# Two decoder layers in one block: counted waits instead of a barrier and a hardware loop

## What was changed

All code is in one block, and each engine's code stands twice, once for each layer, in Python; the hardware loop over layers and `clear_all` are gone. A table PER_LAYER says by how much each semaphore grows in one layer, and every wait adds that (`past`); chunks and outputs are counted on through both layers (`Numbers`), so a result's PSUM bank is its number modulo 2 (also that of the small gate rows). xH, xL and what shared memory with them exist twice, and the layers alternate between the two places.

- **Start.** SP issues the identity, the tokens in two loads (features 0 to 511, then 512 to 1023), the gains and the first four weight chunks, and only then the other constants. DVE's copy of block k is followed by `x_low` of block k-1; ACT does `x_high` of block k as soon as it is copied, and the high parts of chunks 0 and 1 after the second and third.
- **First chunks.** `stats` of the first norm stands inside chunk 1, after its block 1. ACT makes the high part of chunk 2 before the norm factor.
- **`low_chunk`** works in two halves. It is used for the first four chunks of a layer and the ten of `ple`.
- **Layer's end.** In `ple`, ACT's `x_high` (or the last norm's square), DVE's `x_low` and POOL's `add_square` of the next norm follow each block's new h. ACT and POOL also split chunks 0 and 1 of the next layer there, and SP loads the next gains before the loads of `ple`.
- **Last norm.** Its squares are added by POOL during `ple`, no longer by DVE behind it.

The core of the diff, with indentation cut and the counted waits (`past(...) +`) left out except where they are the point:

```diff
-def clear_all():
-    nc.all_engine_barrier()
...
-    nc.sync.sem_clear(range(min(numbers), max(numbers) + 1))
-    nc.all_engine_barrier()
+def past(sem):
+    return now.layer * per_layer[sem.num]
...
+def start_sp(sp):
+    sp.dma_start(consts_in[:, 0, :], c["ident"]).then_inc(s.mask_in, 16)
+    prompt = a["x_prompt"].rearrange("a (i p) d -> p (a i) d", p=P)
+    sp.dma_start(io_tok[:, 0:PT, 0:D // 2], prompt[:, :, 0:D // 2]).then_inc(s.io_in, 16)
+    sp.dma_start(io_tok[0:NS, PT, :], a["x_sample"].rearrange("b t d -> (b t) d")).then_inc(s.io_in, 16)
+    sp.dma_start(io_tok[:, 0:PT, D // 2:D], prompt[:, :, D // 2:D]).then_inc(s.io_in2, 16)
...
+def start_dve(dve):
...
+    for k in range(KD):
+        dve.wait_ge(s.io_turned, 5 * (k + 1))
+        dve.tensor_copy(h[:, k, 0:SEQ], M[:, 2 * (k % 2), :]).then_inc(s.io_copied, 1)
+        dve.tensor_copy(h[:, k, SEQ:T], M[:, 2 * (k % 2) + 1, 0:NS]).then_inc(s.io_copied, 1)
+        if k == 0:
+            dve.wait_ge(s.gain_in, 16 * 3)
+        else:
+            x_low(dve, 0, k - 1, gains[:, 0, :])
+    x_low(dve, 0, KD - 1, gains[:, 0, :])
...
+def start_act(act):
+    act.wait_ge(s.gain_in, 16 * 3)
+    for k in range(KD):
+        act.wait_ge(s.io_copied, 2 * (k + 1))
+        x_high(act, 0, k, sq0, gains[:, 0, :])
+        if k in (1, 2):
+            high_chunk(act, CHUNK["gla"] + k - 1)
+    act.wait_ge(s.const_in, 16 * CONSTS)
+def start_pool(pool):
+    for n in range(SPLIT):
+        low_chunk(pool, n)
+    for k in range(1, KD):
+        add_square(pool, 0, k, sq0)
+    pool.wait_ge(s.const_in, 16 * CONSTS)
...
 def low_chunk(pool, n, kb=KD):
     pool.wait_ge(s.wh_split, n + 1)
-    pool.tensor_tensor(wL[n % SPLIT][:, 0:kb, :], raw[n % RAW][:, 0:kb, :], wH[n % SPLIT][:, 0:kb, :].bitcast(F32),
-                       ALU.subtract).then_inc(s.wl_split, 1)
+    for part in (slice(0, kb // 2), slice(kb // 2, kb)):
+        turned = pool.tensor_tensor(wL[n % SPLIT][:, part, :], raw[n % RAW][:, part, :],
+                                    wH[n % SPLIT][:, part, :].bitcast(F32), ALU.subtract)
+    turned.then_inc(s.wl_split, 1)
...
-with nc.Fori(0, DEPTH) as layer:
+def engines_of(layer):
...
+        if not last:
+            now.next(lambda: load_gains(layer + 1))
...
+        def next_square(k):
+            now.next(lambda: add_square(pool, 0, k, sq0))
         for n in range(10):
             low_chunk(pool, CHUNK["ple"] + n)
+            if n >= 5:
+                next_square(n - 4)
+        for n in range(2):
+            if not last:
+                now.next(lambda: low_chunk(pool, CHUNK["gla"] + n))
+            next_square(6 + n)
...
             if 4 <= at < 2 + KD:
                 high_chunk(act, base + at)
             m = at - 4
+            if m == KD - 2 and not last:
+                now.next(lambda: high_chunk(act, CHUNK["gla"]))
             if m >= 0:
                 act.wait_ge(s.e_lin, m + 1)
                 act.activation(e_g[:, m % 2, :], e_g[:, m % 2, :], ACT.Sigmoid).then_inc(s.e_sig, 1)
+                if m == KD - 1 and not last:
+                    now.next(lambda: high_chunk(act, CHUNK["gla"] + 1))
+                act.wait_ge(s.h_ple, m + 1)
+                if last:
+                    now.next(lambda: final_square(act, m))
+                else:
+                    if m == 0:
+                        act.wait_ge(s.gain_in, 2 * 16 * 3)
+                    now.next(lambda: x_high(act, 0, m, sq0, gains[:, 0, :]))
...
+        if not last and m:
+            now.next(lambda: x_low(dve, 0, m - 1, gains[:, 0, :]))
...
+def stats_between(k):
+    if k == 2:
...
+        stats(pe, 0, sq0)
-panel_chunk(pe, 0, 0, xH, xL, before=x_there(pe, 0))
-stats(pe, 0, sq0)
-panel_chunk(pe, 1, 1, xH, xL)
+panel_chunk(pe, n, out, xH, xL, before=x_there(pe, 0))
+panel_chunk(pe, n + 1, out + 1, xH, xL, before=stats_between)
```

More of the change, by code:

```diff
@@ L150, in program @@
         r_es = fixed.put("r_es", [HEADS, NS])
-        gains = fixed.put("gains", [P, 3, KD])
+        gains = Alternate([fixed.put(f"gains{i}", [P, 3, KD]) for i in range(2)])
         gfin = fixed.put("gfin", [P, KD])
@@ L497, in w_count @@
             slot = slot_chunk % RAW
-            more = 48 if slot == CHUNK["small"] % RAW and slot_chunk >= CHUNK["small"] else 0
+            smalls = [CHUNK.of_first["small"] + layer * CHUNK.per_layer for layer in range(DEPTH)]
+            more = 48 * sum(slot == n % RAW and slot_chunk >= n for n in smalls)
             return 16 * (slot_chunk // RAW + 1) + more + 16 * (per // RAW) * i
@@ new lines, in layer_pool @@
+            def layer_pool(pool):
+                for n in range(SPLIT, 4):
+                    low_chunk(pool, CHUNK["gla"] + n)
+                low_loop(pool, "gla", 12, lambda j: KD, first=1)
+                low_loop(pool, "small", 1, lambda j: KD, per=1)
+                for name in ("ml", "df", "merge0"):
+                    both_loop(pool, name)
+                queries_apart(pool)
+                for name in ("merge1", "merge2"):
+                    both_loop(pool, name)
+                low_loop(pool, "out", 8, lambda j: KD)
+                low_loop(pool, "ffn", 2 * KF, lambda j: KD)
+                low_loop(pool, "down", 4 * KD, lambda j: DOWN_K[j % 4][1], per=8)
+                def next_square(k):
+                    now.next(lambda: add_square(pool, 0, k, sq0))
+                for n in range(10):
+                    low_chunk(pool, CHUNK["ple"] + n)
+                    if n >= 5:
[4 more added lines that the diff above has]
+                    next_square(6 + n)
@@ L2202, in _ @@
             @block.scalar
             def _(act):
+                now.layer = 0
                 step = Steps(act, s.act_step)
[L2205 to L2208 removed]
+                start_act(act)
+                for now.layer in range(DEPTH):
+                    layers[now.layer][2](act, step)
@@ L2209, in _ @@
+                now.layer = DEPTH
                 norm_factor(act, step, 0)
+            @block.tensor
+            def _(pe):
+                now.layer = 0
+                start_pe(pe)
+                for now.layer in range(DEPTH):
+                    layers[now.layer][3](pe)
+                now.layer = DEPTH
+                final_pe(pe)
             @block.vector
             def _(dve):
-                for k in range(1, KD):
-                    add_square(dve, 0, k, sq0)
-                dve.wait_ge(s.r_ready, 1)
@@ L2247 @@
+                for now.layer in range(DEPTH):
+                    layers[now.layer][4](dve, step)
+                now.layer = DEPTH
+                final_dve(dve)
 _INS = ["x_prompt", "x_sample", "cache_k", "cache_v", "state_gla", "state_mlstm_c", "state_mlstm_n", "state_mlstm_m",
```

2929 lines of the change are left out of this document (1481 added, 1448 removed).

## The program it belongs to

```python
def _layer(h, ...):
    xn = _rmsnorm(h, g_mix)                        # h * rsqrt(mean(h*h) + eps) * gain
    proj = einsum('bld,de->ble', xn, w_in)         # split into GLA, mLSTM and attention inputs
    o_a, gla_s = _gla_chunked(...)                 # gated linear attention
    h_m, c, n, m = _mlstm_chunked(...)             # matrix memory
    attn = _diff_attention(...)                    # differential attention, paged keys and values
    gates = sigmoid(xn @ w_gate)
    merged = gates[0]*(o_a @ w_a) + gates[1]*(o_m @ w_m) + gates[2]*(o_d @ w_d)
    h = h + merged @ w_out
    xf = _rmsnorm(h, g_ffn)
    h = h + (silu(xf @ w_ffn_gate) * (xf @ w_ffn_up)) @ w_ffn_down
    h = h + sigmoid(_rmsnorm(h, g_ple) @ w_ple_gate) * (p_l @ w_ple_proj)
    return h, (new keys, values, states)

for l in range(2): h, ... = _layer(h, ...)
y = _rmsnorm(h, g_final)
```

## The kernel as it stood

| | |
|---|---|
| median of 3 runs | 2423.76 us |
| the profiled execution's own time | 2415.43 us |
| its span, first to last instruction | 2413.7 us |
| PE busy | 2275.8 us (94%) |
| POOL busy | 1123.7 us (47%) |
| DVE busy | 1021.5 us (42%) |
| ACT busy | 660.3 us (27%) |
| mean granted TensorE clock | 0.982 |

### Its profile

The page is one execution under the profiler, slowest core; times in us unless marked ns, Lnnn a source line. Parts: engine busy times, 40 slices in busy tenths (PEclk is TensorE's granted clock), DMA queues, the critical chain, the costliest instruction groups (busy, mean ns, idle before and its releaser), DMA issues. The chain is left out here.

```text
span 2413.7 us, 43703 instructions
## 1 busy us (share of the span) xinstructions
PE 2275.8 (94%) x17958; PEld 2172.2 (90%) x17958; DVE 1021.5 (42%) x1273; ACT 660.3 (27%) x990; POOL 1123.7 (47%) x730
## 2 busy tenths in 40 slices
PE   4999999998999999999879999999999999999995
PEld 3989898987999999999869889988789999999995
DVE  4172754642354444313433538365224534441236
ACT  3130313331123222222232131233211322222232
POOL 2474545544744444344245645555357344444441
PEclk8999999999999999999989999999999999999998
DMA  4521415223333222223145241341442323322230
GB/s 100 147 64 51 99 53 122 73 83 114 106 116 88 87 87 87 78 83 100 37 96 133 62 100 50 51 135 43 118 131 84 118 86 87 88 84 80 88 95 38
DMA packets 370870, 213.87 MB, mean 89 GB/s; under 512 B 34290, under 2 KB 356950, under 8 KB 370210
## 3 DMA queue, kind: packets, MB, share of 16 engines
q1 hardware_dynamic: 369186, 205.11, 31.1%
q10 hardware_dynamic: 1536, 6.69, 0.7%
HBM read 195.88 MB, written 15.88 MB: 88 GB/s over the span
## 5 line engine op out<-in xcount | busy, mean ns | idle before, releaser
L544 PE MATMUL G<-xH,wH 128*128 128x272 f32 x3616 | 777.4, 296 | 63.4 <-DVE xL L604 42.7
L544 PE MATMUL G<-xH,wL 128*128 128x272 f32 x3616 | 749.8, 289 | 0.0
L544 PE MATMUL G<-xL,wH 128*128 128x272 f32 x3616 | 748.0, 288 | 0.0
L536 POOL TENSOR_TENSOR wL<-raw,wH 128x1024 fp32r<-128x1024 f32 (+2 forms) x186 | 420.8, 2263 | 596.8 <-ACT wH L1939 290.3
L544 PEld LDWEIGHTS G<-xH,wH 128*128 128x128 f32 x3616 | 568.2, 189 | 99.4 <-POOL wL L471 35.8
L544 PEld LDWEIGHTS G<-xL,wH 128*128 128x128 f32 x3616 | 570.5, 189 | 0.0
L544 PEld LDWEIGHTS G<-xH,wL 128*128 128x128 f32 x3616 | 566.8, 189 | 0.0
L485 POOL TENSOR_TENSOR wH<-raw,ones 128x512 fp32r<-128x512 f32 x240 | 269.3, 1143 | 495.0 <-PE G L544 494.9
L491 POOL TENSOR_TENSOR wL<-raw,wH 128x512 fp32r<-128x512 f32 x240 | 334.9, 1416 | 9.4
L467 ACT ACTIVATE wH<-raw 128x1024 fp32r<-128x1024 f32 (+2 forms) x116 | 105.6, 912 | 360.3 <-PE G L544 339.5
L1939 ACT ACTIVATE wH<-raw 128x1024 fp32r<-128x1024 f32 x82 | 87.0, 1062 | 325.9 <-PE G L544 325.9
(11 more groups left out here) (354 smaller groups left out, 2849.3 us busy)
## 6 DMA issues: line engine op xcount, KB each, us to landing
raw<-in_w_in SPq DMA_DIRECT2D x72, 512.0 KB, 3.9
raw<-in_w_gate SPq DMA_DIRECT2D x48, 512.0 KB, 3.9
raw<-in_w_ffn_gate SPq DMA_DIRECT2D x44, 512.0 KB, 3.8
raw<-in_w_ffn_up SPq DMA_DIRECT2D x44, 512.0 KB, 3.8
raw<-in_w_branch SPq DMA_DIRECT2D x24, 512.0 KB, 3.6
raw<-in_w_ffn_down SPq DMA_DIRECT2D x32, 384.0 KB, 3.3
raw<-in_w_ffn_down SPq DMA_DIRECT2D x32, 320.0 KB, 3.1
d_kr<-in_cache_k SPq DMA_DIRECT2D x32, 256.0 KB, 2.7
```

The lines of the kernel that those rows point to most:

```text
L536: pool.tensor_tensor(wL[n % SPLIT][:, 0:kb(j), :], raw[n % RAW][:, 0:kb(j), :], wH[n % SPLIT][:, 0:kb(j), :].bitcast(F32), ALU.subtract).t ...
L544: mm = pe.matmul(G[:, slot, half, 0:HALF], w[n % SPLIT][:, wk, :], x[:, xk, half * HALF:(half + 1) * HALF], start=(start and at == 0 and w ...
```

## Expected

PE, 94% busy, was taken as the bound, with idleness to remove outside the bodies; start 18.1, turn 26.2 and end 6.8 sum to 51.1 us, which off the median 2423.76 gives 2372.7, said as 2372, range 2359 to 2386.

## Measured

Change in run time: -2.4%.

The changed kernel takes 2366.02 us (median of 4 runs, 2361.72 to 2369.67) where the kernel before takes 2423.28 (4 runs, 2421.15 to 2427.76): ratio 0.9761, 95% interval 0.9739 to 0.9782. It is faster by 57 us; 2372 was predicted, with a range of 2359 to 2386. Its profiled execution took 2365.71 us with a span of 2363.9, which is 49.8 less than the span before.

What follows compares the result with a forecast made beforehand.

Steps and rivals of the forecast that it cites:

- Start: Kernel start up to chunk 2 of the first layer: from 61.77 to 43.7 us, 18.1 saved, bounds 15 to 21.
- Turn: First layer's gates to second layer's chunk 2: from 92.35 to 66.1 us, 26.2 saved, bounds 21.8 to 30.7.
- rounds of 6.4 us: Gate chunks in `ple`: ACT, POOL and DVE need 6.4 us a chunk where PE needs one each 6.06.
- the 2.0 us of waits in the gate chunks: First layer's gate chunks: PE's 1.8 us lead gone after three chunks, then 5 chunks losing 0.4 us each.
- End: After the second layer's gates: last norm's squares and sums beside the gate chunks, 6.8 us saved, between 5 and 7.5.
- High part of chunk 2: Before the norm factor it is hidden; behind it, the split would end 1.5 us after PE is free.
- Bodies: The two layers' long stretches, 1088.53 and 1088.82 us, instructions unchanged: expected to stay at 1088.5 to 1089.
- the test that I tied to it: Bodies longer by more than 2 us each would make rival C right and the prediction wrong.
- rival C: Inner loops of both layers: jumps back stall some 4.7 us each, from 11 stalls the gain is gone; slower, chance 0.03.
- A: No waits in `ple`: turn saves 30.7, start 21, end 7, sum 59, time 2365; chance 0.16.
- B: POOL and ACT become the bound in `ple`: 41 us saved, time 2383; chance 0.18 together with D.
- D: Small gains' transfers hold the weights up: start saves 8, sum 41, time 2383; chance 0.18 together with B.

Runs made afterwards that it cites:

- second set of runs: The changed kernel and the kernel before, both run again without edits: 2369.44 us beside 2419.6, ratio 0.9785.
- the kernel better: The changed kernel with POOL's and DVE's start sums rearranged, h reloaded in two loads, last sum on DVE, earlier transposes and shared copies: 2355.61 us, ratio 0.9721.

## Looking back

### Why the prediction was right, and where it was not

**The sum.** 51.1 us was laid on the median; the medians fell by 57.3 and, in the second set of runs, by 50.2. The three terms measured 58.8 together, less the 9.1 by which the bodies of the profiled execution were longer. So the three terms were 7.7 too small together, and longer bodies, which the sum did not have, took that back in the profiled execution: that 50.2 comes so near to 51.1 is luck.

**Start: 18.1 predicted, 23.5 measured, outside its bounds of 15 to 21.** The mechanism held (the run with the gains behind the tokens). Three sizes were off. The gains landed 1.4 us earlier. The table load was put behind them (1.28), and ran while ACT still waited. And `stats` was taken at half clock, as before: the start ran at full clock (1.00; TensorE idle for 11.4 us of it, before for 32.5), which the bounds left out (1.0 on `stats` alone). Of the rest, 0.9 lies in POOL's sums (11.7, not 12.6) and 0.8 in smaller pieces.

**Turn: 26.2 predicted, 27.9 measured.** The waits were right in kind: rounds of 6.4 us at the end (6.7, 6.1, 6.4) and a wait on the last xL (2.4 predicted, 1.90). The mis-sized term is the 2.0 us of waits in the gate chunks: it was 0.45, since TensorE's lead lasted to the sixth gate chunk and not to the third. That halves lower the waits is shown for the last block only. The run without the overlap puts 9.1 on the overlap; how the other 18.8 divide between the barrier, the loop and the rest stays open.

**End: 6.8 predicted, 7.4 measured**, with 5.1 us from `e_g` to `stats` against 5.2.

**High part of chunk 2: covered, as predicted.** Without the cover it would have cost 3.3 and 1.9 us, not 1.5.

**Bodies: "stay at 1088.5 to 1089" was wrong**, and so was the test that I tied to it. They were more than 2 us longer, which by my own words would have made rival C right. They were longer for another reason: the step that failed is taking the body of one execution as the body of the code, at full clock throughout. Under the 1.00 of the earlier trace rows lay 3.4 and 6.8 us of half clock already, and the old code showed a body of 1096.1 with 20.5 us of it. The idle time of TensorE was 28.5 and 29.8 us where the kernel before had 27.6 to 29.3 in its four bodies, so no jump stalled for long. The sign to name would have been idle time, or net length.

**Rivals.** A foresaw waits near nothing, 30.7 for the turn and 21 for the start. Of the waits 2.35 us were measured, about midway between it and my 4.4; its start was nearer than mine, its turn was not, and its 2365 is closer to the first median. B did not come: POOL and DVE held the rounds to 6.4. D did not come: gains at 11.6. C did not come: no stall of the kind in the bodies, which agrees with putting the new code at nothing.

### What to carry to other kernels

Cut a profile where the work is the same before and after, and compare idle time and busy time apart: busy time that grows with equal instructions is the clock, not the schedule. Profile the kernel before twice before you tie a test to a length of a thousand microseconds. When copies or sums at a kernel's end get faster, look at what they release: here the gain came only once the stores could begin earlier.

### What the runs showed of the hardware

- A wait of about 1.1 us on TensorE was followed by up to 6.8 us at half clock in one execution and by none in another; over the 28 bodies profiled, half clock came to between 0 and 24 us in a body, and so to as much as 12 us of a layer's time. It goes with the idleness (2 of 8 against 14 of 16, and 2 of 4 in the kernel before) and not with that alone. Whether the changed kernel draws more of it than the kernel before stays open: 3.4 to 20.5 us in the four bodies of the kernel before, 9.4 in the mean, and 13.7 to 20.5 in the four of the changed kernel, 16.3 in the mean.
- The stores of y in the kernel better moved 408 GB/s at a busy share of 1.03. The Trainium skill (DMA: Bandwidth & Descriptors, section "Specifications") gives 435 GB/s as the fabric's ceiling, and about 358 as a core's limit to memory, half of what two cores share; the stores of the one core here passed the second and not the first.
